# Four LayerNorms in two halves of columns, with shifts and sums moved ahead behind down projections

**Profile.** How to read it: one execution, slowest core, us unless ns; L and a number is a source line. 1 busy time by engine, 2 the same in 40 slices (tenths; PEclk the granted TensorE clock), 3 DMA queues, 4 the chain that set the end, 5 groups by cost and what they waited for, 6 DMA issues and landing times.

```text
span 2506.5 us, 33281 instructions
## 1 busy us (share of the span) xinstructions
PE 2457.9 (98%) x11238; PEld 1900.1 (76%) x11238; DVE 1567.8 (63%) x2255; ACT 1038.5 (41%) x1574; POOL 975.0 (39%) x421
## 2 busy tenths in 40 slices
PE   9999999999999999999999999999999999999998
PEld 6777788888777688888777467888877746788886
DVE  7654663777677766177778657515557875751555
ACT  5444552332344554123463654313336365431333
POOL 2232444444310045444455034444455504443443
PEclk9999999999999999999999999999999999999999
DMA  5222323232322233223222022323322202222232
GB/s 178 88 82 66 97 92 105 92 103 94 101 86 79 64 101 101 91 92 105 80 88 71 14 70 82 104 88 101 105 80 88 76 13 72 84 102 91 92 105 80
DMA packets 66510, 219.59 MB, mean 88 GB/s; under 512 B 8552, under 2 KB 8808, under 8 KB 66288
## 3 DMA queue, kind: packets, MB, share of 16 engines
q1 hardware_dynamic: 64384, 214.79, 26.2%
q10 hardware_dynamic: 2032, 3.56, 0.4%
HBM read 209.91 MB, written 2.11 MB: 85 GB/s over the span
## 4 chain that ended last, share of the span: by engine, by line
PE 86%; DVE 6%; ACT 3%; issue 3%; POOL 1%; DMA 0%; SPq 0%; DVEq 0%; POOLq 0%; ACTq 0%
PE bank_G L685 25%; PE bank_G L687 25%; PE bank_G L686 25%; PE bank_X L2435 1%; PE bank_S L1825 1%; PE bank_X L1853 1%; PE bank_O L2071 1%; PE bank_O L1839 1%; PE bank_S L2060 1%; PE bank_S L1612 1%; PE bank_S L2339 1%; PE bank_O L1622 1%; PE bank_O L2536 1%; PE bank_X L2083 0%; PE bank_X L2524 0%
## 5 line engine op out<-in xcount | busy, mean ns | idle before, releaser
L566 POOL TENSOR_TENSOR wlo<-raw,whi 128x1024 fp32r<-128x1024 f32 (+2 forms) x361 | 884.4, 2451 | 1478.7 <-ACT whi L656 1423.4
L685 PE MATMUL bank_G<-n_hi,whi 128*128 128x512 f32 x2216 | 881.8, 398 | 7.9 <-POOL wlo L566 3.2
L687 PE MATMUL bank_G<-n_hi,wlo 128*128 128x512 f32 x2216 | 864.1, 390 | 0.0
L686 PE MATMUL bank_G<-n_lo,whi 128*128 128x512 f32 x2216 | 863.3, 390 | 0.0
L656 ACT ACTIVATE whi<-raw 128x1024 fp32r<-128x1024 f32 (+2 forms) x389 | 404.3, 1041 | 676.0 <-PE bank_G L687 675.4
L685 PEld LDWEIGHTS bank_G<-n_hi,whi 128*128 128x128 f32 x2216 | 416.5, 188 | 110.3 <-issue 13.2
L687 PEld LDWEIGHTS bank_G<-n_hi,wlo 128*128 128x128 f32 x2216 | 416.1, 188 | 88.2
L686 PEld LDWEIGHTS bank_G<-n_lo,whi 128*128 128x128 f32 x2216 | 416.6, 188 | 86.8 <-issue 4.3
L685 PE MATMUL bank_G<-a_hi,whi 128*128 128x512 f32 x704 | 275.2, 391 | 0.0
L686 PE MATMUL bank_G<-a_lo,whi 128*128 128x512 f32 x704 | 274.1, 389 | 0.0
L687 PE MATMUL bank_G<-a_hi,wlo 128*128 128x512 f32 x704 | 274.0, 389 | 0.0
(11 more groups left out here) (358 smaller groups left out, 2859.7 us busy)
## 6 DMA issues: line engine op xcount, KB each, us to landing
raw<-in_w_mix_in SPq DMA_DIRECT2D x40, 512.0 KB, 3.3
raw<-in_w_hyb_in SPq DMA_DIRECT2D x25, 512.0 KB, 3.3
raw<-in_w_diff_in SPq DMA_DIRECT2D x24, 512.0 KB, 3.3
raw<-in_w_up0a SPq DMA_DIRECT2D x22, 512.0 KB, 3.3
raw<-in_w_up0b SPq DMA_DIRECT2D x22, 512.0 KB, 3.2
raw<-in_w_up1a SPq DMA_DIRECT2D x22, 512.0 KB, 3.2
raw<-in_w_up1b SPq DMA_DIRECT2D x22, 512.0 KB, 3.2
raw<-in_w_up2a SPq DMA_DIRECT2D x22, 512.0 KB, 3.3
```

Of the source, the lines that this page charges most:

```text
L566: pool.tensor_tensor(b.wlo[:, g.slot, w], b.raw[:, g.slot, w], b.whi[:, g.slot, w], ALU.subtract).then_inc(b.lo_ready, 1)
L685: pe.matmul(out, b.whi[:, g.slot, w], hi[:, hi_at + k, :], start=(k == 0), stop=False)
L686: pe.matmul(out, b.whi[:, g.slot, w], lo[:, lo_at + k, :], start=False, stop=False)
L687: mm = pe.matmul(out, b.wlo[:, g.slot, w], hi[:, hi_at + k, :], start=False, stop=(k == pieces - 1))
```

**Starting point.**

| What | Before |
|---|---|
| time, median of three | 2508.33 us |
| span of the profiled execution | 2506.5 us |
| TensorE (PE) busy | 2457.9 us, 98% |
| VectorE (DVE) busy | 1567.8 us, 63% |
| ScalarE (ACT) busy | 1038.5 us, 41% |
| GpSimd (POOL) busy | 975.0 us, 39% |
| share of TensorE in the chain that ended last | 86% |
| granted TensorE clock in all 40 slices of the span | 9 tenths or more |

**Task.**

```python
def layer_norm(x, g, b):
    xf = x.astype(jnp.float32)
    mu = jnp.mean(xf, axis=-1, keepdims=True)
    var = jnp.mean(jnp.square(xf - mu), axis=-1, keepdims=True)
    return ((xf - mu) * lax.rsqrt(var + EPS) * g.astype(jnp.float32) + b.astype(jnp.float32)).astype(x.dtype)

def second_block(...):
    h = layer_norm(x, ln_in_g, ln_in_b)
    for l in range(DEPTH):
        mix = token_mixers(h, ...)
        h = layer_norm(DN_ALPHA * h + mix, ln1_g[l], ln1_b[l])
        h = layer_norm(DN_ALPHA * h + conv_ffn(h, w_ffn_up[l], w_ffn_dw[l], w_ffn_down[l]), ln2_g[l], ln2_b[l])
    return h
```

**Change tried.** In norms 1 to 4 the last slice goes through the moments, the variance and the root in two halves of 256 columns, each with a bank and semaphore counts of its own. VectorE takes the mean from the bank (before: ScalarE), and centres one slice in place of two in norms 1 to 3; GpSimd centres the rest. Behind the down projections (norms 2 and 4, `ahead`) slices 5 to 7 are shifted before their last product is added, the last addition is done in halves, ScalarE squares the mean that VectorE wrote, and TensorE's sums of the stored slices stand before the last three pieces of the last tile, not behind them. The fills behind norms 1 to 3 go from 4 to 3.

```diff
-FILL = (5, 4, 4, 4)
+FILL = (5, 3, 3, 3)
+COLUMNS = (slice(0, T // 2), slice(T // 2, T))
...
+        self.ahead = n > 0 and not self.narrow
+        self.shifts = {3: (0, 1, 2, 3), 4: (4, 5), 5: (6,), 6: (7,)} if self.ahead else self.squares
...
+        self.by_dve = (2, 1, 1, 1, 2)[n]
...
+    def parts(self, k):
+        return (slice(0, T),) if self.plain or k < KD - 1 else COLUMNS
...
+def norm_first_pe(pe, b, x, src, start=False):
+    for n, c in enumerate(x.parts(KD - 1)):
+        pe.matmul(first_bank(b, n)[:, c], b.k["ones"], src[:, c], start=start, stop=False)
...
 def norm_tile_pe(pe, b, x, m):
...
-    else:
-        pe.wait_ge(b.shift_summed, x.added("q6"))
-        first(b.acc[:, :], True)
-        second(b.mixed[:, 0], True)
+    elif not x.ahead:
+        norm_sums_pe(pe, b, x)
...
-    pe.wait_ge(b.shifted, 8 * x.n + 8)
-    pe.matmul(b.O[:, 0, :], b.k["ones"], b.h[:, 7, :], start=False, stop=True).then_inc(b.first_moment, 1)
-    pe.wait_ge(b.shift_squared, 8 * x.n + 8)
-    pe.matmul(b.S[:, 1, :], b.k["ones"], square_at(b, x, 7), start=False, stop=True).then_inc(b.second_moment, 1)
+    for n, c in enumerate(x.parts(KD - 1)):
+        norm_shifted(pe, b, x, KD - 1, n)
+        pe.matmul(first_bank(b, n)[:, c], b.k["ones"], b.h[:, 7, c], start=False, stop=True).then_inc(b.first_moment, 1)
+    for n, c in enumerate(x.parts(KD - 1)):
+        pe.wait_ge(b.shift_squared, x.square0 + KD + n)
+        pe.matmul(second_bank(b, n)[:, c], b.k["ones"], square_at(b, x, 7)[:, c], start=False,
+                  stop=True).then_inc(b.second_moment, 1)
+
+def norm_sums_pe(pe, b, x):
+    pe.wait_ge(b.shift_summed, x.added("q6"))
+    norm_first_pe(pe, b, x, b.acc[:, :], True)
+    norm_second_pe(pe, b, x, b.mixed[:, 0], True)
...
 def norm_products_pe(pe, b, x, hi, lo, pieces, ready):
...
-        gemm(pe, b, Index(x.g0 + m), hi, lo, pieces)
+        if x.ahead and m == KD - 1:
+            gemm(pe, b, Index(x.g0 + m), hi, lo, pieces, None, range(pieces - 3))
+            norm_sums_pe(pe, b, x)
+            gemm(pe, b, Index(x.g0 + m), hi, lo, pieces, None, range(pieces - 3, pieces))
+        else:
+            gemm(pe, b, Index(x.g0 + m), hi, lo, pieces)
...
 def norm_end_act(act, b, x):
...
+    for s, c in enumerate(x.parts(KD - 1)):
+        if x.ahead:
+            act.wait_ge(b.mean_taken, x.half0 + s + 1)
+            act.activation(b.acc[:, c], b.mean[:, c], ACT.Square).then_inc(b.moment_squared, 1)
+        else:
+            act.wait_ge(b.first_moment, x.half0 + s + 1)
+            act.activation(b.acc[:, c], first_bank(b, s)[:, c], ACT.Square, scale=1.0 / D).then_inc(b.moment_squared, 1)
...
+    for s, c in enumerate(x.parts(KD - 1)):
+        act.wait_ge(b.variance_ready, x.half0 + s + 1)
+        act.activation(b.rstd[:, c], b.rstd[:, c], ACT.Ln, bias=b.zero if x.plain else b.eps2).then_inc(b.scale_ready, 1)
+        act.wait_ge(b.scale_ready, x.scale0 + 2 * s + 1)
+        act.activation(b.S[:, 0, c], b.rstd[:, c], ACT.Exp, scale=-0.5).then_inc(b.scale_ready, 1)
...
 def norm_tile_dve(dve, b, x, m):
...
+    if x.ahead and m == KD - 1:
+        g = Index(x.g0 + m)
+        dve.wait_ge(b.gemm_done, g.n + 1)
+        for c, done in zip(COLUMNS, (b.first_half, b.evacuated)):
+            dve.tensor_tensor(h[m][:, c], h[m][:, c], b.G[:, g.slot, c], ALU.add).then_inc(done, 1)
+    else:
+        residual_dve(dve, b, Index(x.g0 + m), m)
...
 def norm_end_dve(dve, b, x):
...
+    def take_mean():
+        for s, c in enumerate(COLUMNS):
+            dve.wait_ge(b.first_moment, x.half0 + s + 1)
+            dve.tensor_scalar(b.mean[:, c], first_bank(b, s)[:, c], 1.0 / D, None, ALU.mult).then_inc(b.mean_taken, 1)
...
+    elif x.ahead:
+        take_mean()
+        take_variance()
+        dve.wait_ge(b.mean_taken, x.half0 + 2)
+    else:
+        take_variance()
+        take_mean()
+        dve.wait_ge(b.mean_taken, x.half0 + 2)
```

**Effect.** New time over old: 1.0013, so close to no change.

The time went from 2508.66 us to 2512.49 us (medians of 20 runs each); the ratio is 1.0013, with a 95% interval of 1.0007 to 1.0019, or +3.3 us (1.8 to 4.8). The profiled executions went from a span of 2506.5 us to one of 2510.4 us. TensorE's busy time stayed (2457.9 us before, 2457.5 us after), so the added time is time in which TensorE waits.

The account below looks back on a forecast made before the run. TensorE (98% busy) sets the time, stopped around a LayerNorm by the serial chain from last product to next projection. Terms 1.4 + 0.1 + 0.1 were summed as +1.5 us, giving 2509.8 us; range 2506.3 to 2511.8.

Parts of the forecast that it names:

- the bound of 0.2%: Whole kernel: a difference within 5 us counts as no change; chances faster 0.03, same 0.94, slower 0.03.
- The passes of the sums: Norm behind a down projection: four passes now run inside the last product, where nothing hides them, about 1.75 us.
- The wait for VectorE's sums: Norm behind a down projection: VectorE's sums end at 1866.32, three pieces before the end is 1865.45; TensorE stalls 0.9 us.
- The chain from the last product to the next projection: Norm behind a down projection: last shift taken out, steps halved, 6.1 us instead of 7.4, 1.25 us gained.
- The norms behind output projections (1 and 3): Variance by halves gains about 0.3 us, but GpSimd's slice 1 comes no earlier than slice 2 did: 0 to +0.1 us each.
- Norm 4, the last: GpSimd's centring carries the end; mean 1.6 us sooner behind a last product ending 1.75 us later: +0.1 us.
- the net term for norm 2: Norm behind a down projection: shorter chain against exposed passes and TensorE's stall, net about +1.4 us.
- The strongest way in which I said it could be slower: GpSimd's seven slices and late sums each hold TensorE 1.5 to 2 us in all four norms: 2515 us; slower 0.03.

Follow-up runs that it names:

- sums behind again: Changed kernel with TensorE's sums of the stored slices put back behind the last product of norms 2 and 4; 2507.74 us, ratio to before 0.9999.
- sums ahead alone: Kernel before with only the sums of norms 2 and 4 put before the last three pieces; 2513.98 us, ratio to before 1.0022.
- halves alone: Changed kernel with norms 2 and 4 keeping shifts as before, sums behind the last product, mean after the variance; 2509.75 us, ratio to before 1.0004.

**Why the prediction was wrong.**

The forecast was 2509.8 us, between 2506.3 and 2511.8, and no change by the bound of 0.2%. The kernel took 2512.49 us: the bound held, the range did not.

The main cause was forecast and is shown. Behind the down projections (norms 2 and 4) the change puts TensorE's sums of the stored slices into the last product. Before, they ran while TensorE waited for VectorE to add that product to the last slice (the last residual) and to shift it, and cost nothing. In the kernel before, with this part alone, the time rose from 2508.12 to 2513.98 us (ratio 1.0022, 1.0012 to 1.0031). In the changed kernel, with this part alone undone, it was 2507.74 us (ratio to before 0.9999).

Point by point:

- The passes of the sums were put at 1.75 us, and cost 1.80 to 1.82 us. Right.
- The wait for VectorE's sums, at norm 2, was put at 0.9 us. TensorE waited 0.87 us, but the last residual of norm 2 came 1.16 us earlier once the sums stood before the last piece only, where nothing waits. A little small: the forecast counted three pieces back from the end of the last matmul, to 1865.45, but in the profile before the first of their matmuls starts at 1865.28, 1.04 us ahead of the end of VectorE's sums (1866.32).
- The chain from the last product to the next projection was put at 6.1 us in place of 7.4. From the start of the last residual it took 6.11 us, against 7.33. Right.
- So norm 2 was to lose 1.4 us, and the next projection started 1.76 us later.
- The norms behind output projections (1 and 3) were put at 0 to 0.1 us each, and lost 0.18 and 0.15 us: GpSimd, held by two weight subtractions, brings slice 1 late. Right in kind. Norm 4, the last, was put at 0.1 us, and lost 0.12 us.

The step that failed is the net term for norm 2, "about +1.4 us here": it ended at the first product of the next projection. Up to the third tile of that projection norm 2 lost 2.72 us. The missing 0.96 us came 14 us later, on ScalarE: the issue of a load took 1.56 us in place of 0.45, and TensorE waited 1.17 us for the copy behind it, where it had waited 0.21 us before. Twelve copies without use in ScalarE's program made that issue short and the next one long, and gave back 0.45 us. In each of the six traces with a long issue it follows the start of a packet of the instruction queue and ends 0.37 us after that packet does, so it goes with where such a packet falls, and not with the norm; what sets that place is open. Nothing in the rows that I read could have given it. The Trainium skill ("Runtime: NRT & Kernel Launch", section "Instruction fetch mechanics") says that instructions are fetched in blocks of 16 KiB by the sequencer's own queue, and that crossing a block is mostly hidden. The size agrees with the profile (58 packets of the larger instruction queue, 0.95 MB); beside these six issues the cost was not hidden.

The four norms together cost 2.9 us by the traces, against 1.5 forecast (the forecast's terms as written, 1.4, 0.1 and 0.1, add up to 1.6). That alone would have stayed in the range: 2508.66 + 2.9 is 2511.6 us. The rest of the 3.8 us between the medians I can't put down to the norms. The times of both kernels lie in groups some 1.7 us apart, and compared group with group (2508.3 with 2511.2 us, 2510.0 with 2512.8 us) the change costs 2.8 to 2.9 us, as the traces say; but 3 of the 20 executions before lay in a lower group, near 2506.6 us, and none after. The traces show one thing of this size: a group of attention matmuls, which the change doesn't touch, took 3.65 us in one profiled execution and 5.35 us in the other. That it makes the groups of times is argued, not shown, and whether the change has a part in how often they occur is open. The forecast had no term for it.

The strongest way in which I said it could be slower was that GpSimd's seven slices and the late sums hold TensorE for 1.5 to 2 us in every norm. The late sums did so (1.8 us and more), but only in norms 2 and 4, and the forecast's sum had them. GpSimd's seventh slice did not: with two slices back on VectorE the kernel took 2512.94 us, against 2512.49, and the norms behind the output projections got 0.2 us longer.

**What to carry to other kernels.**

Work that fills a wait, as TensorE's sums over the stored slices did, is free only there. Before moving it ahead to shorten the chain behind it, compare what the chain gains (1.2 us here) with the full length of the moved work (1.8 us) and with the time at which its inputs are ready (1.16 us of delay). With the sums left in the wait, the rest of the change brought 0.34 us at one norm and 0.70 us at another, too little to see in the time (2507.74 against 2508.12 us): the last residual and its shift were done earlier, but TensorE's first moment then had to follow the sums, so another branch ended the wait. And a change of a few microseconds in a long program should be read from marks inside the trace, since untouched code can move by as much.

**What the runs showed of the hardware that was not expected.**

- Behind norm 2, a load's issue from ScalarE's queue took 0.45 us, but 1.06 to 1.56 us where it started 0.15 to 0.26 us behind the start of a packet of the instruction queue; it then ended 0.37 us behind the packet's end. This holds in the six traces of six with the changed program, for one issue in each; none of the other issues on ScalarE took more than 0.6 us.
- A pass over 256 columns of f32 is half one over 512: the sums started 0.43 us apart per pair of 256-column passes, as per single pass of 512, so the halves cost TensorE nothing in these passes.

Of the two groups of 16 attention matmuls of 128x512 onto 64 columns in a layer, the second took 3.65 us in every profile. The first took 3.65 us in the last layer in four profiles (before, sums behind again, sums ahead alone, halves alone) and 5.35 us in the other four, with the same code; in the layer ahead of it, 5.13 to 5.35 us in seven and 3.65 us in one. In the profile before, its weight loads start 0.43 us apart; in the profile after, most start 0.85 us apart. Some of these loads, in the timeline before:

```profile
2052.44 0.14 PEld L1622 LDWEIGHTS bank_O<-pt,mx 128*64 128x64 f32 x2 [0.28 <-issue]
2052.87 0.14 PEld L1622 LDWEIGHTS bank_O<-pt,mx 128*64 128x64 f32 x2 [0.28 <-issue]
```

and after:

```profile
2054.92 0.24 PEld L1708 LDWEIGHTS bank_O<-pt,mx 128*64 128x64 f32 x2 [0.61 <-issue]
2055.77 0.24 PEld L1708 LDWEIGHTS bank_O<-pt,mx 128*64 128x64 f32 x2 [0.61 <-issue]
```

The times of one kernel also lie in groups some 1.7 us apart (before: near 2506.6, 2508.3 and 2510.0 us, with 3, 9 and 8 of 20 executions; after: near 2511.2 and 2512.8 us, with 9 and 11). The profile before, with one group of matmuls at the slow rate in the two layers together, lies by its span in the middle group of times; the profile after, with two, lies in the upper one. In five of the other six the time lies likewise; in one (sums ahead alone, 2513.3 us) it lies between two groups. That these are the same thing is argued, not shown: no run sets the rate, and what decides it is open.
